# A second set of raw weight buffers, relu squares on ScalarE, and a new order of products in the crossed MLP of a two-layer decoder step

**Profiler page.** The page is one execution under the profiler, slowest core; times in us unless marked ns, Lnnn a source line. Parts: engine busy times, 40 slices in busy tenths (PEclk is TensorE's granted clock), DMA queues, the critical chain, the costliest instruction groups (busy, mean ns, idle before and its releaser), DMA issues.

```text
span 1481.0 us, 28381 instructions
## 1 busy us (share of the span) xinstructions
PE 1379.9 (93%) x11193; PEld 1254.6 (85%) x11193; DVE 903.5 (61%) x1510; ACT 551.1 (37%) x1035; POOL 412.5 (28%) x356
## 2 busy tenths in 40 slices
PE   7999998999899889889999999999988998998997
PEld 7656666799889889889988878899988998998996
DVE  4457775347856857854366455454776686685435
ACT  5356661335323323322254443353632332332222
POOL 2220033022623524415410000002163262352531
PEclk9999998999999999999999999999999999999999
DMA  8400024222234133233314223233122422413321
GB/s 245 118 8 1 1 69 127 70 61 72 58 85 116 31 100 98 57 99 100 89 44 143 74 79 116 75 100 86 43 80 64 114 58 79 120 49 93 101 72 61
DMA packets 203923, 120.56 MB, mean 81 GB/s; under 512 B 13991, under 2 KB 199617, under 8 KB 203809
## 3 DMA queue, kind: packets, MB, share of 16 engines
q1 hardware_dynamic: 197776, 104.74, 25.3%
q0 software_dynamic: 6032, 14.24, 3.1%
HBM read 111.37 MB, written 7.59 MB: 80 GB/s over the span
## 4 chain that ended last, share of the span: by engine, by line
PE 60%; DVE 16%; issue 7%; DMA 6%; ACT 5%; POOL 5%; SPq 0%; DVEq 0%; POOLq 0%; ACTq 0%
PE ps L2263 29%; PE ps L2325 5%; DMA w_raw<-in_mlp_w_down_dram 4%; PE ps L2737 4%; PE ps L2764 3%; POOL s_form L904 2%; DVE w_lo L1897 2%; PE ps L2333 2%; DMA w_raw<-in_mlp_w_up_dram 2%; DVE h_lo L1915 2%; PE ps L2501 2%; PE ps L2665 1%; DVE w_lo L1890 1%; DVE y L1592 1%; POOL s_form L909 1%
## 5 line engine op out<-in xcount | busy, mean ns | idle before, releaser
L2263 PE MATMUL ps<-act_hi,w_hi 128*128 128x280 f32 (+1 forms) x1408 | 297.3, 292 | 4.5 <-DVE relu L1875 2.7
L2263 PE MATMUL ps<-act_hi,w_lo 128*128 128x280 f32 (+1 forms) x1408 | 294.5, 290 | 0.0
L2263 PE MATMUL ps<-act_lo,w_hi 128*128 128x280 f32 (+1 forms) x1408 | 293.6, 290 | 0.0
L2764 PE MATMUL ps<-h_hi,w_hi 128*128 128x280 f32 (+1 forms) x672 | 205.8, 306 | 55.9 <-DVE y L1970 33.8
L2263 PEld LDWEIGHTS ps<-act_hi,w_hi 128*128 128x128 f32 x1408 | 222.7, 189 | 10.9 <-issue 9.8
L2263 PEld LDWEIGHTS ps<-act_hi,w_lo 128*128 128x128 f32 x1408 | 223.3, 189 | 0.0
L2263 PEld LDWEIGHTS ps<-act_lo,w_hi 128*128 128x128 f32 x1408 | 222.5, 188 | 0.0
L2764 PE MATMUL ps<-h_hi,w_lo 128*128 128x280 f32 (+1 forms) x672 | 200.2, 298 | 0.0
L2764 PE MATMUL ps<-h_lo,w_hi 128*128 128x280 f32 (+1 forms) x672 | 200.2, 298 | 0.0
L2764 PEld LDWEIGHTS ps<-h_hi,w_hi 128*128 128x128 f32 x672 | 132.2, 197 | 67.0 <-DVE y L1970 38.8
L1013 ACT CAST w_hi<-w_raw 128x1024 fp32r<-128x1024 f32 x76 | 79.4, 1047 | 240.2 <-PE ps L2263 180.8
(11 more groups left out here) (358 smaller groups left out, 2616.0 us busy)
## 6 DMA issues: line engine op xcount, KB each, us to landing
w_raw<-in_mlp_w_up_dram SPq DMA_DIRECT2D x64, 512.0 KB, 4.1
w_raw<-in_mlp_w_down_dram SPq DMA_DIRECT2D x64, 512.0 KB, 4.2
w_raw<-in_gla_w_in_dram SPq DMA_DIRECT2D x24, 512.0 KB, 3.9
pg_ckv<-in_cache_ckv_dram SPq DMA_DIRECT2D x64, 128.0 KB, 2.4
w_raw<-in_mla_w_o_dram SPq DMA_DIRECT2D x8, 512.0 KB, 5.3
sts<-in_state_gla_dram POOLq DMA_DIRECT2D x4, 1024.0 KB, 6.7
out_dram<-sts POOLq DMA_DIRECT2D x4, 1024.0 KB, 5.1
w_raw<-in_gla_w_o_dram SPq DMA_DIRECT2D x8, 512.0 KB, 4.1
```

Source lines behind the costliest of these rows:

```text
L2263: last = nc.tensor.matmul(out[:, h, 0:n], w[:, c, :], a[:, c, t0 + n * h:t0 + n * h + n], start=(c == 0 and k == 0), stop=(c == DC - 1 and ...
L2764: last = nc.tensor.matmul(out, wt[w][:, k, :], h[:, unit, p, 0:n], start=(start and p == 0 and m == 0), stop=(p == 3 and m == 2), skip_gro ...
```

**Timings so far.**

| what | value |
|---|---|
| time, median of 3 | 1479.21 us (1478.96 to 1483.38) |
| the profiled execution's own time, and its span | 1482.78 us, 1481.0 us |
| busy: PE, DVE, ACT, POOL | 1379.9, 903.5, 551.1, 412.5 us |
| mean granted TensorE clock | 0.977 of full speed |
| chain that ended last, by engine | PE 60%, DVE 16%, issue 7%, DMA 6%, ACT 5%, POOL 5% |

**Task.**

```python
def sq_relu_mlp(h, w_up, w_down):      # h: tokens x 1024, w_up: 1024 x 4096, w_down: 4096 x 1024
    return jnp.square(jax.nn.relu(h @ w_up)) @ w_down
...
xp = xp + rmsnorm(sq_relu_mlp(rmsnorm(xp, norm_pre_mlp[i]), mlp_w_up[i], mlp_w_down[i]), norm_post_mlp[i])
```

**Modification.**

- Raw blocks of even pairs go to a new set of two buffers (`w_pair`), those of odd pairs to `w_raw`. A pair's load waits for the pair two before it, and the even set's first load for the third pair of the quarter before.
- ScalarE squares the relu output (`hidden_square`) and then rounds it; VectorE subtracts the low part (`hidden_low`). GpSimd keeps the three weight sums alone.
- For the second to fourth pair of a quarter, the products that were second and third change places, so the first weight form is read by products 1 and 2, and `CROSS_LAST` frees its slot after the second. VectorE's reads follow that order.
- VectorE's work in an up step is put in another order, and the fourth weight form stands before read 5.
- SyncE's loop over quarters is unrolled. In the GLA, matmuls of one array shape are issued together.

```diff
-Q_GROUPS, Q_ITEMS, Q_RAWS, Q_PAIRS = 24, 36, 16, 4
+Q_GROUPS, Q_ITEMS, Q_RAWS, Q_PAIRS = 24, 36, 12, 4
-CROSS_LAST = (3, 5, 6, 7)
+CROSS_LAST = ((3, 5, 6, 7),) + 3 * ((2, 5, 6, 7),)
...
+        def pair_raws(i):
+            return w_raw if i % 2 else w_pair
...
-            def load_pairs(layer, q):
+            def load_pair(layer, q, i):
...
-                        sp.wait_ge(w_split, q * Q_GROUPS + (g0 + (cross_group(i - 1, 2) if i else 6 + s) + 1))
+                        sp.wait_ge(w_split, q * Q_GROUPS + (g0 + (6 + k if i == 1 else cross_group(i - 2, 2)) + 1))
...
-                nc.gpsimd.tensor_tensor(sq2[:, t0:T], r[:, t0:T], r[:, t0:T], ALU.mult).then_inc(relu_squared, 1)
...
+                nc.scalar.activation(h2[k % 2][:, t0:T], r[:, t0:T], ACT.Square).then_inc(relu_squared, 1)
...
-                nc.scalar.activation(dst, src, ACT.Square).then_inc(h_rounded, 1)
+                nc.scalar.copy(dst, src).then_inc(h_rounded, 1)
...
-                nc.gpsimd.tensor_tensor(h_lo[:, units, p, 0:n], src, h_hi[:, units, p, 0:n].bitcast(F32), ALU.subtract)\
+                nc.vector.tensor_tensor(h_lo[:, units, p, 0:n], src, h_hi[:, units, p, 0:n].bitcast(F32), ALU.subtract)\
                     .then_inc(h_ready, 1)
...
             def up_step(layer, q, k):
+                if k % 2 == 0:
+                    first_form(layer, q, k // 2)
+                    hidden_low(layer, q, k, True)
+                    first_low(layer, q, k // 2)
+                else:
+                    other_forms(layer, q, k // 2)
+                    hidden_low(layer, q, k, True)
+                    if k < 7:
+                        other_low(layer, q, k // 2)
                 if k < SPLIT:
                     split_up(layer, q, k + SPLIT)
...
                 # reads of a pair, on VectorE
+                else:
+                    read(2, y[:, j, first], c, before=1)
+                    following(0)
+                    read(3, y[:, j:j + 2, second], both(b), fresh=True)
+                    read(4, y[:, j, second], d, before=3)
                 if i < Q_PAIRS - 1:
                     fourth_form(layer, q, i + 1)
+                read(5, y[:, j, second], a, before=4)
...
                 # products of a pair, on TensorE
+                if i == 0:
+                    fifth_product()
                 for p in range(4):
                     hidden_ready(2 * p + 1)
                     last = chunk_product(c, 0, 2 * p + 1, B21, p)
                 last.then_inc(blk_mm, 1)
+                if i:
+                    fifth_product()
```

More of the change, by code:

```diff
@@ L219, in freed @@
     if k < 0:
-        return cross_item(Q_PAIRS - 1) + CROSS_LAST[k + SPLIT] - Q_ITEMS
-    return k + 1 if k < 8 else cross_item((k - 8) // 4) + CROSS_LAST[k % 4]
+        return cross_item(Q_PAIRS - 1) + CROSS_LAST[Q_PAIRS - 1][k + SPLIT] - Q_ITEMS
+    return k + 1 if k < 8 else cross_item((k - 8) // 4) + CROSS_LAST[(k - 8) // 4][k % 4]
 def token_half(c, h):
@@ L450, in trunk @@
             h_hi = sb_in(s, "h_hi", [P, UNITS, DC // 2, HALF], F32R)
+            with ExitStack() as s2:
+                w_pair = [sb_in(s2, f"w_pair{i}", [P, DC, P]) for i in range(2)]
             sqy = sb_in(s, "sqy", [P, 3, T])
+            relu_third = sb_in(s, "relu_2", [P, T])
             with ExitStack() as s2:
@@ L458, in trunk @@
             h2 = [sb_in(s, f"h2_{i}", [P, T]) for i in range(2)]
-            relu += [sb_in(s, "relu_2", [P, T])]
+            relu += [relu_third]
         with ExitStack() as s:
@@ L555, in trunk @@
         ones_set = sem("ones_set")
-        gain_turned = sem("gain_turned")
+        once_mm = sem("once_mm")
         gain_placed = sem("gain_placed")
@@ L595, in trunk @@
         h_ready = sem("h_ready")
+        pair_loaded = sem("pair_loaded")
         s_made = sem("s_made")
@@ L701, in raw_count, with wait_pair @@
             return 16 * (raw_at(g) // RAW + 1)
-        def pair_raws(layer, i):
-            r = raw_at(G_MLP[layer]) + 8 + 2 * i
-            return 16 * (r // RAW + 1)
+        def pair_raws(i):
+            return w_raw if i % 2 else w_pair
+        def wait_pair(engine, layer, q, i, k):
+            if i % 2:
+                r = raw_at(G_MLP[layer]) + 8 + 2 * (i // 2)
+                engine.wait_ge(w_loaded[k], q * (8 * Q_RAWS) + 16 * (r // RAW + 1))
+            else:
+                engine.wait_ge(pair_loaded, q * 64 + 32 * (layer * CROSSED * 2 + i // 2 + 1))
         def token_cols(layer):
@@ L778, in load_up @@
                 for k in range(8):
-                    if k < RAW and not (isinstance(q, int) and q == 0):
+                    if k < RAW and q:
                         sp.wait_ge(w_split, q * Q_GROUPS + (g0 - Q_GROUPS + cross_group(Q_PAIRS - 1, 2) + 1))
@@ L783, in load_up @@
                     sp.dma_start(w_raw[k % RAW][:], cols(mlp_w_up[layer], q * D + k * P)).then_inc(w_loaded[k % RAW], 16)
-            def load_pairs(layer, q):
+            def load_pair(layer, q, i):
                 g0 = G_MLP[layer]
-                for i in range(Q_PAIRS):
-                    for s in range(RAW):
-                        sp.wait_ge(w_split, q * Q_GROUPS + (g0 + (cross_group(i - 1, 2) if i else 6 + s) + 1))
-                        sp.dma_start(w_raw[s][:], cols(mlp_w_down[layer][bass.ds(q * D, D), :], (2 * i + s) * P))\
-                            .then_inc(w_loaded[s], 16)
+                rows = mlp_w_down[layer][q * D:q * D + D, :]
+                for k in range(2):
+                    if i == 0:
+                        if q == 0:
+                            sp.wait_ge(w_split, g0 + 6 + 1)
+                        else:
+                            sp.wait_ge(w_split, q * Q_GROUPS + (g0 - Q_GROUPS + cross_group(Q_PAIRS - 2, 2) + 1))
+                    else:
+                        sp.wait_ge(w_split, q * Q_GROUPS + (g0 + (6 + k if i == 1 else cross_group(i - 2, 2)) + 1))
+                    sp.dma_start(pair_raws(i)[k][:], cols(rows, (2 * i + k) * P))\
+                        .then_inc(w_loaded[k] if i % 2 else pair_loaded, 16)
             def mlp(layer):
-                load_up(layer, 0)
-                load_pairs(layer, 0)
-                with sp.Fori(1, CROSSED) as q:
+                for q in range(CROSSED):
+                    if q:
+                        load_pair(layer, q, 0)
                     load_up(layer, q)
-                    load_pairs(layer, q)
+                    for i in range(1 if q else 0, Q_PAIRS):
+                        load_pair(layer, q, i)
                 load_up(layer, CROSSED)
@@ L874, in add_halves @@
                             .then_inc(half_added, 1)
[L876 to L884, removed]
-                nc.gpsimd.tensor_tensor(sq2[:, t0:T], r[:, t0:T], r[:, t0:T], ALU.mult).then_inc(relu_squared, 1)
[L886 to L893, removed]
-                nc.gpsimd.tensor_tensor(h_lo[:, units, p, 0:n], src, h_hi[:, units, p, 0:n].bitcast(F32), ALU.subtract)\
-                    .then_inc(h_ready, 1)
@@ L897, in weight_forms @@
-            def weight_forms(layer, q, i):
[L899 to L902, removed]
+            def weight_forms(layer, q, i):
+                raw, raw2 = pair_raws(i)
+                g = G_MLP[layer] + (cross_group(i - 1, 0) if i else cross_group(Q_PAIRS - 1, 0) - Q_GROUPS)
+                later = i or not isinstance(q, int)
+                wait_pair(pool, layer, q, i, 0)
+                wait_pair(pool, layer, q, i, 1)
+                if later:
+                    pool.wait_ge(w_split, q * Q_GROUPS + (g + 1 + 1))
+                    pool.wait_ge(s4_made, q * 4 + (layer * CROSSED * 4 + i))
@@ L903, in weight_forms @@
                 s1, s2 = [s_form[:, a, 0:4 * P].rearrange("p (c n) -> p c n", n=P) for a in range(2)]
                 nc.gpsimd.tensor_tensor(s1, raw2[:, 0:DC:2, :], raw2[:, 1:DC:2, :], ALU.add).then_inc(s_made, 1)
-                pool.wait_ge(s_made, k + 1)
+                pool.wait_ge(s_made, q * 12 + (layer * CROSSED * 12 + 3 * i + 1))
                 nc.gpsimd.tensor_tensor(s2, s1, raw[:, 0:DC:2, :], ALU.subtract).then_inc(s_made, 1)
-                if i:
-                    pool.wait_ge(w_split, q * Q_GROUPS + (G_MLP[layer] + cross_group(i - 1, 3) + 1))
+                if later:
+                    pool.wait_ge(w_split, q * Q_GROUPS + (g + 3 + 1))
@@ L909, in weight_forms @@
                 nc.gpsimd.tensor_tensor(s3_form[:], raw[:, 0:DC:2, :], raw2[:, 0:DC:2, :], ALU.subtract).then_inc(s_made, 1)
[L911 to L918, removed]
             def mlp(layer):
-                crossed_quarter(layer, 0, True)
+                for i in range(Q_PAIRS):
+                    weight_forms(layer, 0, i)
@@ L923, in mlp @@
                 with pool.Fori(1, CROSSED) as q:
-                    crossed_quarter(layer, q, False)
-                for k in range(8):
-                    hidden_low(layer, CROSSED, k, relu[k % 2], False)
+                    for i in range(Q_PAIRS):
```

(119 more changed lines are left out.)

10 lines of the change are left out of this document (4 added, 6 removed).

**Effect.** The kernel now needs 3.8% less time.

The changed kernel takes 1424.56 us (median of 4 runs, 1423.42 to 1425.19); the kernel before took 1481.3 us beside it (1478.96 to 1484.09). The ratio is 0.9615, with a 95% interval of 0.9593 to 0.9638. A later comparison gave 1425.02 against 1478.76, a ratio of 0.963 (0.9605 to 0.9655).

A forecast was written before the change was run, and what follows sets the result against it. It took TensorE as the bound, kept waiting by weights in the crossed quarters: 80 us excess for both layers, less 22 staying, wins 58; 1479 - 58 = 1421 us, range 1403 to 1452.

The forecast's parts named there:

- TensorE's own pace as the floor: Crossed quarters: at 0.129 us a matmul, three pair and two up phases need 228.4 us a layer, against 268.4 taken.
- the excess is more than waits: Before the crossed products: 55.9 of 80 us is recorded idle; the rest is matmuls taking up to 602 ns after gaps.
- the pace of load, sums and split: Crossed quarters' later pairs: one buffer set spaces loads 14.3 us apart, 3.5 over TensorE's own; two sets go below 10.8.
- VectorE gains the low parts: Hidden values' low parts move to VectorE: 0.73 us for 560 elements, about 4.5 us a quarter, fitting into the up phase.
- What stays: First pair's start and handover to the next quarter's up weights: 3 to 4 us a quarter remain, some 22 in all.
- the GLA order: GLA matmuls of one array shape issued together: counted as nothing in the forecast.
- The way to the other side: VectorE answers reads later: 3 us in each of 24 pairs costs 72 us, giving 1493; chance of slower 0.07.

**Why the prediction was right, and where its reasons were not.**

The main cause: in the crossed quarters (those whose down part runs in seven products instead of eight) two limits lay side by side, and the change lifted both. One was the loop of load, weight sums and split through a single set of raw buffers, 14.3 us a pair where TensorE needs 10.8. The other was the hidden values' way through GpSimd, and VectorE's slowness beside it, at the start of the pairs: a subtraction of 280 elements took VectorE 1565 ns beside GpSimd's hidden work and 539 in the changed kernel. With the single set put back alone the kernel took 1475.18 us, ratio 0.9984; with the hidden work put back on GpSimd, and ScalarE's and VectorE's order in an up step with it, 1459.81, ratio 0.9883; with both parts of the change in place the ratio was 0.9615.

In the crossed stretches of the trace (in each layer from the first crossed product to the first down block of the last quarter), 628.2 us before, the second set alone is worth 21.0 us, the move off GpSimd alone 0.3, the two together 48.0. All three figures include the cost of the new order of products. With both parts it came to 8.5 us (580.2 against 571.7 with the old order in each quarter's last pair). With one part it was not measured; six times 0.75 us of reads in the chains give 4.5, so by this estimate the second set alone would be worth some 25 us without it, and the move alone some 5.

- The prediction took TensorE's own pace as the floor, saw 80 us over it, left 22 and said 1421 us; 1424.56 were measured. The floor was the sound part: whichever engine was in the way, a kernel that lifts both limits ends near it. It was also right that the excess is more than waits, because matmuls run slower after them: of the 48.0 us won, 32.4 are idle time of TensorE (54.4 us before, 22.0 now) and 15.6 are the same matmuls in less time.
- It put the excess down to the load loop, called this "the pace of load, sums and split", and credited all 58 us to the second set. That was half of it, and here its mechanism failed. With two sets and hidden work on GpSimd 21.0 of the 48.0 us came; hidden values were still late at the first pair of each quarter. The trace of the kernel before showed this: 9.7 us of TensorE's idle time before the crossed products ended with VectorE's low part of the first hidden form. In the kernel with two sets and hidden work on GpSimd these were still 9.2 us; in the changed kernel they are gone (2.0 us end with another low part). The prediction lumped them with the rest.
- It counted the move off GpSimd as a cost alone: "VectorE gains the low parts", 4.5 us a quarter that fit. The cost was as sized (0.74 us for 560 elements, 0.73 predicted), but the sign was wrong. With hidden work put back on GpSimd VectorE was busy for 928.7 us; in the changed kernel for 892.9, of which 48.2 are the low parts it took over. The same operations thus cost 928.7 - (892.9 - 48.2) = 84 us more of VectorE's busy time beside a busy GpSimd. With two raw sets in place, the move won 27.0 us in the crossed stretches (607.2 to 580.2), where the prediction had it at nothing. This is the other half of the step that failed.
- What stays was undersized. It allowed some 22 us for both layers together; of its 80, 32 stayed (80 less 48.0). By the same reckoning the first layer, 293.1 us from its first crossed product to its last quarter's down blocks, less 49.4 for the last up blocks and 228.4 at TensorE's pace, keeps 15.3 us over that pace, which is 5.1 a quarter and not 3 to 4. Part of it is the new order of products in the last pair of a quarter: with the old order in that pair alone the kernel took 1416.71 us against 1425.02. VectorE splits the next quarter's first up weights late, and the new order leaves 1.21 us of reads after that split where the old one leaves 0.45; behind two of the six last pairs the matmuls that follow also ran slower, 24 in 4.90 and 4.80 us in place of some 3.3.
- It counted the GLA order as nothing; it is 3 us or a little more of its stretch (207.3 us with the old order, 204.2 with the new).
- So the total was near partly by luck: 58 us were to come from the crossed stretches, 48.0 did, and 11.3 came between the profiled spans from the GLA and the rest, which the sum had left out. Some of the rest repeats: from the first layer's last down blocks to the second layer's first crossed product the kernel before took 395.1 us, the one with hidden work on GpSimd 391.4, and the five runs with both the move and the new GLA order 386.3 to 389.0. What else is in the 11.3 may be the difference between single executions.
- The way to the other side, VectorE late in every pair, did not happen: two pairs in a row ran 168 matmuls in 21.96 us.

**What to carry to other kernels.**

Where a stage has an excess over its own bound, list every wait that ends in it before one is given the whole: two limits that lie side by side don't add, and curing one can be worth little until the other is cured (0.3 us here for the move off GpSimd, 27.0 once the second set was there). Before work is moved between GpSimd and VectorE, compare VectorE's operations of one shape with and without GpSimd at work: the receiver can come out ahead. In an engine that works in order, count what stands between a late item and the result that another engine waits for; putting two products and their reads back into the old order there, in the last pair of a quarter alone, was worth 8 us.

**What the hardware showed.**

VectorE's subtraction of 280 elements with two SBUF inputs took 451 and 539 ns in two kernels where GpSimd made only weight sums in the MLP, and 1565 ns where it also squared and subtracted hidden values, whose subtractions took 1827 ns on average. VectorE's relu from PSUM with one SBUF input took 740 and 738 ns, unchanged. The Trainium skill, page "SBUF — State Buffer", section "SBUF: two separate sides", states that VectorE operations with two SBUF inputs and GpSimd operations that read SBUF take a shared pair of ports in turn, each for its whole instruction. By that rule the subtraction waits and the relu does not, and the traces agree with both.

Grouping the GLA's matmuls by array shape leaves out eight changes of shape per head (twelve become four), 32 in all, and its stretch fell by 3.1 us between the changed kernel and the same kernel with the old order, by an estimate about 0.1 us for each. The Trainium skill, page "TensorEngine Tiling (Array Packing)", section "Tiling Modes", states that a change of tiling mode drains TensorE; the trace agrees in direction: the idle column of these rows shows nothing of it, but the prompt's full-array matmuls took 418 ns on average mixed and 379 grouped.
